# A gated encoder layer on eight cores: in the first block, the second tile's pieces and second turn go ahead of the first tile's z, and its c and h are finished ahead of the first tile's b

## The chip, the cores and the metric

The kernel runs on the eight cores of one Trainium2 chip. Each core takes 2048 of the 16384 tokens (2 sequences of 8192) plus a halo of 32 tokens ahead of them, and computes both layers for them without talking to another core. The metric is the device time of the slowest core, in microseconds.

## The reference, cut to what matters

```python
for l in range(DEPTH):                       # DEPTH = 2
    hn = rmsnorm(x, pre_norm[l])             # x: 1024 channels, float32
    proj = einsum('bsd,dc->bsc', hn, w_in[l])    # 3072 columns
    b_a, c_a, h_a, z_a = four slices of 512;  u_b, z_b = two slices of 512
    y_a = b_a * causal_depthwise_conv3(c_a * h_a, conv_w[l], conv_b[l]) * silu(z_a)
    y_b = multiscale_pool(u_b, w_pool[l], pool_scale[l]) * silu(z_b)
    x = x + rmsnorm(einsum('bsc,cd->bsd', concat([y_a, y_b]), w_out[l]), post_norm[l])
```

`multiscale_pool` is a trailing mean over 2, 4, 8 or 16 tokens minus the input, and a 128 by 128 map for each of four channel groups.

## The kernel before, in words

**Tiles and blocks.** A core's 2080 tokens are cut into five tiles i of 416, 384, 384, 512 and 384 tokens. Channels lie across the 128 partitions, tokens along the free dimension. The projected channels are cut into four blocks j. For a tile and a block TensorE computes six products of 8 matmuls each (eight chunks of the 1024 input channels): c, h, z, b of the convolution and u, z of the pooling. They are the stages AC, AH, AZ, AB, BU and BZ, all issued by `project` (lines L654 and L661). In layer 0 the first two tiles are worked through together, block by block.

**A part of a tile.** A tile comes in parts of 128 tokens. For each part ScalarE squares and sums x (stage PQ, L792) and takes the root (PR, L800 and L803). VectorE multiplies x by the root and the gain into the buffer `xt` (XT, L916). TensorE turns it by eight matmuls with the identity (TR, L688), and VectorE copies the turned part out of PSUM into `xs` (L922). "Turn" below is TR together with this copy. Tile 1 has the parts 0, 1 and 2; the title's second turn is that of part 1, and "second sum" is its PQ and PR.

**Pieces.** In block 0, tile 1's c and h are not computed in one run of matmuls. Stage HC computes one 128-token piece of c, and HH one piece of h (L673), as each part gets turned; AC and AH of tile 1 then compute only the last piece (L661, 128 columns).

**Banks.** Every product, turn and map takes the next of the eight PSUM banks in turn, by its place in the order (`nG`). Before it writes, it waits until the group that had this bank eight places earlier has been copied or multiplied out (`wait_drained`):

```python
if kind == "AC":
    e.wait_ge(c_copied, nA[s])
elif kind == "AH":
    e.wait_ge(ch_done, nA[("AC", l, b, i)])
```

A piece has no place of its own: HC takes the bank of its AC, and HH that of its AH. So the places of tile 1's AC and AH set what HC and HH wait for. A bank that held h is free once VectorE has multiplied it with c (`ch`, L934), one that held c once ScalarE has copied it (`c`, L820).

**The order.** One list of stages, written by hand in `plan_stages`, sets the order on every engine; each engine walks it and does what is its own. A transfer of GpSimd's queue stands in the same list: `due` counts down with every `group`. WP is the product that folds the pooling map into the weights of u (L730, ScalarE copies it, L813). AT is ScalarE's first tap of the convolution (L827) and VectorE's other two (L945). The product with b is L952, and GpSimd's product with silu(z) is L1151.

**Transfers.** SyncE loads x part by part (L582); it issues parts 1 and 2 of tile 1 only when parts 2 and 3 of tile 0 have landed. GpSimd's queue loads the weights of block 0 one product at a time (L1067), each behind a part of x, then the map's operands (L1070, L1076), then block 1's (L1080, L1083).

Of the kernel before, what the change touches and what calls it, by code (L numbers as in the profile page):

```python
# [96 lines left out]
def plan_stages():  # L97
# [10 lines left out]
    def put(*stages):  # L108
        order.extend(stages)

    def group(stage):

        put(stage)
        if stage[0] == "OH" or (stage[0] == "OM" and stage[2] % 2 == 1) or (stage[0] == "OL" and stage[2] % 4 == 3):
            part = (stage[1], stage[2] // (4 if stage[0] == "OL" else 2), stage[3])
            due.append([1, ("OR",) + part])
            due.append([3 if blocks_left else 1, ("OX",) + part])
        for d in due:
            d[0] -= 1
        while any(d[0] <= 0 for d in due):  # L120
            ready = next(d for d in due if d[0] <= 0)
            due.remove(ready)
            put(ready[1])
# [73 lines left out]

    def first_block():

        group(("AC", 0, 0, 0))  # L200
        put(("WM", 0, 8, 0), ("XT", 0, 0, 1), ("TR", 0, 0, 1), ("PQ", 0, 1, 1), ("PR", 0, 1, 1), ("XT", 0, 1, 1))
        group(("AH", 0, 0, 0))
        put(("PQ", 0, 2, 1), ("PR", 0, 2, 1), ("WS", 0, 0, 0), ("HC", 0, 0, 1), ("HH", 0, 0, 1))
        group(("AZ", 0, 0, 0))
        put(("TR", 0, 1, 1), ("XT", 0, 2, 1), ("HC", 0, 1, 1), ("HH", 0, 1, 1))
        put(("WP", 0, 0, 0), ("WP", 0, 0, 1), ("TR", 0, 2, 1), ("AT", 0, 0, 0))
        group(("AB", 0, 0, 0))
        group(("AC", 0, 0, 1))
        group(("AH", 0, 0, 1))
        put(("AT", 0, 0, 1))  # L210
        group(("AZ", 0, 0, 1))
        group(("BU", 0, 0, 0))
        put(*[("UH",) + b for b in following.pop(0)])
        group(("BZ", 0, 0, 0))
        group(("BP", 0, 0, 0))
        group(("BU", 0, 0, 1))
        put(*[("UH",) + b for b in following.pop(0)])
        group(("AB", 0, 0, 1))
        put(("WP", 0, 1, 0), ("WP", 0, 1, 1))
        group(("BZ", 0, 0, 1))  # L220
        group(("BP", 0, 0, 1))
# [20 lines left out]
    out = out_of(0, 0)  # L242
    put(("LX", 0, 0, 2), ("LG", 0, 1, 0))
    first_block()
    for j in range(1, NJ):
        block(0, j, 0, [], third[j - 2] if j >= 2 else [])
# [1006 lines left out]
```

## Time and profile before

| | |
|---|---|
| median of 3 runs | 477.94 us (477.92 to 479.12) |
| the profiled execution | 477.9 us, span of its slowest core (core 3) 476.4 us |
| spans of the eight cores | 475.2 to 476.4 us |
| TensorE busy | 463.4 us (97%), 2698 matmuls |
| VectorE, ScalarE, GpSimd busy | 334.7, 202.6, 187.2 us |
| granted TensorE clock, mean of a core | 0.997 to 1.000 |

A span runs from the first to the last instruction of a core. The profiled execution's own time is 1.5 us above its longest span. Times in rows count from the start of the core's span.

### The profile page before, as it was taken

Reading aid. Unit: us, or ns where it says so; the run is one execution under the profiler, and the core shown is the slowest. Engines: PE = TensorE matmul, PEld = TensorE weight load, DVE = VectorE, ACT = ScalarE, POOL = GpSimd, SP = SyncE. Lnnn points to the kernel's source line nnn. Section 1 sums busy time; section 2 is a strip of 40 time slices with the busy share of each in tenths; the row PEclk is TensorE's granted clock in tenths of the full one; section 3 lists DMA queues with packets and bytes.
Section 4 is the critical chain, followed back from the end, with each engine's and each line's share of the span. In section 5 each row is a group of like instructions: output and inputs, shape, how many; then the busy total and the mean of one; then the engine's idle time right before and its main releaser. Section 6 shows DMA issues by size and latency. Waiting matters only on the chain.

```text
span 476.4 us, 9766 instructions; the slowest of 8 cores (475.2 to 476.4 us)
## 1 busy us (share of the span) xinstructions
PE 463.4 (97%) x2698; PEld 254.1 (53%) x2698; DVE 334.7 (70%) x501; ACT 202.6 (43%) x448; POOL 187.2 (39%) x345
## 2 busy tenths in 40 slices
PE   6799999999999999999999999999999999999995
PEld 4665665555554444555555565555555444455552
DVE  3657577868766776877667778768677577666766
ACT  5743444454434442654444434334443433333335
POOL 3324324555624453453254335425543343232121
PEclk9999999999999999999999999999999999999998
DMA  7999997491101104233989377312321132101114
GB/s 198 206 164 202 202 166 100 106 271 23 23 2 22 23 11 79 29 68 62 158 129 146 63 135 126 63 56 69 88 68 46 22 68 67 44 1 47 45 44 177
DMA packets 37927, 43.09 MB, mean 90 GB/s; under 512 B 29137, under 2 KB 29265, under 8 KB 37362
## 3 DMA queue, kind: packets, MB, share of 16 engines
q0 software_dynamic: 4752, 17.04, 22.9%
q1 hardware_dynamic: 33120, 25.42, 20.9%
q8 instruction: 23, 0.38, 0.3%
q14 instruction: 30, 0.25, 0.2%
q10 hardware_dynamic: 2, 0.00, 0.0%
HBM read 44.23 MB, written 8.39 MB: 110 GB/s over the span
## 4 chain that ended last, share of the span: by engine, by line
PE 95%; DVE 1%; DMA 1%; issue 1%; ACT 1%; DVEq 0%; ACTq 0%
PE bank L661 70%; PE bank L770 23%; DMA x_sb<-x_in 1%; DVE xt L916 1%; PE bank L730 1%; PE bank L688 1%; ACT squares L792 0%; PE bank L673 0%; PE bank L749 0%; PE bank L705 0%; PE bank L699 0%; DVE x_sb L1041 0%; DVE xs L922 0%; DVEq L568 0%; ACT pre L800 0%
## 5 line engine op out<-in xcount | busy, mean ns | idle before, releaser
L661 PE MATMUL bank<-xs,win 128*128 128x384 bf16 (+5 forms) x1920 | 343.1, 336 | 0.0
L661 PEld LDWEIGHTS bank<-xs,win 128*128 128x128 bf16 x1920 | 186.1, 98 | 147.3 <-issue 0.8
L770 PE MATMUL bank<-wout,y 128*128 128x512 bf16 x504 | 117.6, 379 | 0.0
L1151 POOL TENSOR_TENSOR y<-c,sz 128x384 bf16<-128x384 f32 (+2 forms) x40 | 43.5, 1087 | 160.3 <-DVE c L952 118.4
L770 PEld LDWEIGHTS bank<-wout,y 128*128 128x128 bf16 x504 | 49.3, 98 | 55.0
L1020 DVE TENSOR_TENSOR og<-bank,gpost 128x512 f32<-128x512 f32 x63 | 43.1, 688 | 49.9 <-ACT squares L866 49.5
L827 ACT ACTIVATE c<-ch,par_sb 128x384 f32<-128x384 f32 (+2 forms) x40 | 29.2, 729 | 104.3 <-DVE ch L934 104.2
L866 ACT ACTIVATE squares<-bank 128x512 bf16<-128x512 f32 x63 | 37.4, 594 | 81.8 <-PE bank L770 81.7
L945 DVE SCALAR_TENSOR_TENSOR c<-ch,par_sb,c 128x384 f32<-128x384 f32 (+2 forms) x80 | 51.5, 644 | 20.9 <-ACT c L827 15.3
L849 ACT ACTIVATE sz<-bank 128x384 f32<-128x384 f32 (+2 forms) x80 | 39.5, 502 | 15.5 <-PE bank L661 15.2
L916 DVE SCALAR_TENSOR_TENSOR xt<-x_sb,pre,gpre 128x1024 bf16<-128x1024 f32 x32 | 41.0, 1281 | 4.6 <-POOL pre L1096 2.8
L1134 POOL COPY ccarry<-ch 128x2 f32<-128x2 f32 x32 | 18.9, 591 | 62.9 <-DVE ch L934 62.0
L1041 DVE SCALAR_TENSOR_TENSOR x_sb<-og,post,x_sb 128x1024 f32<-128x1024 f32 (+1 forms) x33 | 41.1, 1248 | 2.8 <-ACT post L887 1.5
L969 DVE TENSOR_TENSOR s<-s 128x384 f32<-128x384 f32 (+11 forms) x60 | 37.6, 627 | 6.6 <-DVE s L969 0.5
L969 DVE TENSOR_TENSOR s<-u 128x384 f32<-128x384 f32 (+11 forms) x40 | 24.2, 605 | 21.2 <-ACT u L837 20.6
L837 ACT ACTIVATE u<-bank 128x384 f32<-128x384 f32 (+9 forms) x40 | 20.6, 514 | 38.0 <-PE bank L661 38.0
L792 ACT ACTIVATE squares<-x_sb 128x1024 bf16<-128x1024 f32 x32 | 33.6, 1051 | 4.2 <-DMA x_sb<-x_in 4.2
L981 DVE SCALAR_TENSOR_TENSOR s<-s,u 128x384 f32<-128x384 f32 (+2 forms) x40 | 25.6, 639 | 4.8 <-DVE s L969 0.5
L999 DVE SCALAR_TENSOR_TENSOR y<-s,par_sb,sz 128x384 bf16<-128x384 f32 (+2 forms) x40 | 26.3, 657 | 3.6 <-PE bank L770 3.1
L952 DVE TENSOR_TENSOR c<-c,bank 128x384 f32<-128x384 f32 (+2 forms) x40 | 23.1, 578 | 7.9 <-PE bank L661 7.1
L820 ACT ACTIVATE c<-bank 128x384 f32<-128x384 f32 (+3 forms) x40 | 20.3, 508 | 14.2 <-PE bank L661 13.9
L1096 POOL TENSOR_TENSOR pre<-pre,power 128x1 f32<-128x1 f32 (+1 forms) x27 | 23.5, 869 | 4.3 <-POOL pre L1093 0.4
(74 smaller groups left out, 233.8 us busy)
## 6 DMA issues: line engine op xcount, KB each, us to landing
x_sb<-x_in SPq DMA_DIRECT2D x16, 512.0 KB, 9.6
o<-x_sb SPq DMA_DIRECT2D x15, 512.0 KB, 2.6
win<-w_in POOLq DMA_DIRECT2D x7, 768.0 KB, 13.1
wout<-w_out POOLq DMA_DIRECT2D x4, 1024.0 KB, 24.1
win<-w_in POOLq DMA_DIRECT2D x7, 512.0 KB, 8.9
win<-w_in POOLq DMA_DIRECT2D x5, 256.0 KB, 10.9
og<-w_u POOLq DMA_DIRECT2D x4, 256.0 KB, 14.4
gpost<-gains SPq DMA_DIRECT2D x2, 512.0 KB, 13.2
```

Source lines behind the costliest of these rows:

```text
L661: mm = e.matmul(b[:, f:w], lhsT=win_sb[j][:, q, k, :], rhs=xs_of(l, i)[:, k, f:w], start=(k == 0), stop=(k == KC - 1))
L770: mm = e.matmul(bank[0:rows, :], lhsT=y_of(l, i)[:, k, at:at + rows], rhs=wout_sb[:, h, k, :], start=(k == order[0]), stop=(k == order[-1]))
L792: e.activation(out=squares_sb[0:rows, :], in_=x_of(b, i), func=AF.Square, scale=1.0 / 32, accum_out=pre_sb[0:rows, nPQ[s] - 1, 0:1]).then_ ...
L827: e.activation(out=c_sb[n % 2][:, fo:w], in_=ch_sb[n % 2][:, CH + fo:CH + w], func=AF.Identity, scale=pc(base + PC_CW + 8 + b), bias=pc(ba ...
L849: e.activation(out=sz_sb[n % 3][:, fo:w], in_=bank_of(s)[:, fo:w], func=AF.Silu).then_inc(silu_done, 1)
L866: e.activation(out=squares_sb[0:rows, HALF * (b % 2):HALF * (b % 2) + HALF], in_=bank_of(s)[0:rows, :], func=AF.Square, scale=1.0 / 32, ac ...
L916: e.scalar_tensor_tensor(out=xt_sb[n % 2][0:rows, :], in0=x_of(b, i), scalar=pre_sb[0:rows, q - 1, 2:3], op0=ALU.mult, in1=gpre_sb[0:rows, :],
L945: e.scalar_tensor_tensor(out=c_sb[n % 2][:, fo:w], in0=ch_sb[n % 2][:, tap + fo:tap + w], scalar=pc(base + PC_CW + tap * 4 + b), op0=ALU.mult,
L969: e.tensor_tensor(out=dst[:, at:UH + w], in0=src[:, at:UH + w], in1=src[:, at - h:UH + w - h], op=ALU.add).then_inc(add_done, 1)
L1020: e.tensor_tensor(out=og_sb[n % 2][0:rows, HALF * h:HALF * h + HALF], in0=bank_of(s)[0:rows, :], in1=gpost_sb[0:rows, HALF * h:HALF * h + ...
L1041: e.scalar_tensor_tensor(out=x_of(b, i)[:, cols], in0=og_sb[n % 2][0:rows, cols], scalar=post_sb[0:rows, n - 1, 5:6], op0=ALU.mult, in1=x_ ...
L1151: e.tensor_tensor(out=y_of(l, i)[:, b, fo:w], in0=c_sb[n % 2][:, fo:w], in1=sz_sb[z % 3][:, fo:w], op=ALU.mult).then_inc(ya_done, 1)
```

## The change

It reorders stages of `first_block` and nothing else; each engine issues the same number of instructions. The second sum (PQ, PR of tile 1's part 1) goes ahead of AC. The second turn and the third part's XT go ahead of AZ of tile 0. Tile 1's AC, AH, AT and AZ go ahead of AB of tile 0.

```diff
     def first_block():
 
+        put(("PQ", 0, 1, 1), ("PR", 0, 1, 1))
         group(("AC", 0, 0, 0))
-        put(("WM", 0, 8, 0), ("XT", 0, 0, 1), ("TR", 0, 0, 1), ("PQ", 0, 1, 1), ("PR", 0, 1, 1), ("XT", 0, 1, 1))
+        put(("WM", 0, 8, 0), ("XT", 0, 0, 1), ("TR", 0, 0, 1), ("XT", 0, 1, 1))
         group(("AH", 0, 0, 0))
-        put(("PQ", 0, 2, 1), ("PR", 0, 2, 1), ("WS", 0, 0, 0), ("HC", 0, 0, 1), ("HH", 0, 0, 1))
+        put(("PQ", 0, 2, 1), ("PR", 0, 2, 1), ("WS", 0, 0, 0))
+        put(("HC", 0, 0, 1), ("HH", 0, 0, 1), ("TR", 0, 1, 1), ("XT", 0, 2, 1))
         group(("AZ", 0, 0, 0))
-        put(("TR", 0, 1, 1), ("XT", 0, 2, 1), ("HC", 0, 1, 1), ("HH", 0, 1, 1))
-        put(("WP", 0, 0, 0), ("WP", 0, 0, 1), ("TR", 0, 2, 1), ("AT", 0, 0, 0))
-        group(("AB", 0, 0, 0))
+        put(("HC", 0, 1, 1), ("HH", 0, 1, 1), ("TR", 0, 2, 1))
+        put(("WP", 0, 0, 0), ("WP", 0, 0, 1), ("AT", 0, 0, 0))
         group(("AC", 0, 0, 1))
         group(("AH", 0, 0, 1))
         put(("AT", 0, 0, 1))
         group(("AZ", 0, 0, 1))
+        group(("AB", 0, 0, 0))
         group(("BU", 0, 0, 0))
```

TensorE in the first block, before. `xs0` is tile 0 and `xs1` tile 1; the rows run from AH of tile 0 (402 columns) to the last piece of tile 1's c, and the two 400-column rows are z and b of tile 0.

```order
L661 MATMUL bank6<-xs0,win0 128x402 x8
L673 MATMUL bank5<-xs1,win0 128x128 x8
L673 MATMUL bank6<-xs1,win0 128x128 x8
L661 MATMUL bank7<-xs0,win0 128x400 x8
L688 MATMUL bank0<-ident,xt0 128x128 x8
L673 MATMUL bank5<-xs1,win0 128x128 x8
L673 MATMUL bank6<-xs1,win0 128x128 x8
L730 MATMUL bank1<-wpool,og1 128x128 x4
L730 MATMUL bank2<-wpool,og1 128x128 x4
L688 MATMUL bank3<-ident,xt1 128x128 x8
L661 MATMUL bank4<-xs0,win0 128x400 x8
L661 MATMUL bank5<-xs1,win0 128x128 x8
```

The same place now (the line numbers of the changed kernel are two higher).

```order
L663 MATMUL bank6<-xs0,win0 128x402 x8
L675 MATMUL bank4<-xs1,win0 128x128 x8
L675 MATMUL bank5<-xs1,win0 128x128 x8
L690 MATMUL bank7<-ident,xt0 128x128 x8
L663 MATMUL bank0<-xs0,win0 128x400 x8
L675 MATMUL bank4<-xs1,win0 128x128 x8
L675 MATMUL bank5<-xs1,win0 128x128 x8
L690 MATMUL bank1<-ident,xt1 128x128 x8
L732 MATMUL bank2<-wpool,og1 128x128 x4
L732 MATMUL bank3<-wpool,og1 128x128 x4
L663 MATMUL bank4<-xs1,win0 128x128 x8
L663 MATMUL bank5<-xs1,win0 128x128 x8
```

The pieces of tile 1 go from banks 5 and 6 to banks 4 and 5; bank 6 held h of tile 0, bank 4 its c, bank 5 the turn of tile 1's first part. The second turn stands ahead of z, the third ahead of the map product, and b has left the list (it now stands behind z of tile 1).

ScalarE in the first block, before: from the root of tile 1's first part to the silu of tile 0's z.

```order
L803 ACTIVATE pre<-pre 128x1
L820 ACTIVATE c1<-bank4 128x402
L792 ACTIVATE squares,pre<-x_sb 128x1024
L800 ACTIVATE pre<-pre,eps 128x1
L803 ACTIVATE pre<-pre 128x1
L792 ACTIVATE squares,pre<-x_sb 128x1024
L800 ACTIVATE pre<-pre,eps 128x1
L803 ACTIVATE pre<-pre 128x1
L805 ACTIVATE warm<-ones 128x1
L849 ACTIVATE sz1<-bank7 128x400
```

The same place now.

```order
L805 ACTIVATE pre<-pre 128x1
L794 ACTIVATE squares,pre<-x_sb 128x1024
L802 ACTIVATE pre<-pre,eps 128x1
L805 ACTIVATE pre<-pre 128x1
L822 ACTIVATE c1<-bank4 128x402
L794 ACTIVATE squares,pre<-x_sb 128x1024
L802 ACTIVATE pre<-pre,eps 128x1
L805 ACTIVATE pre<-pre 128x1
L807 ACTIVATE warm<-ones 128x1
L851 ACTIVATE sz1<-bank0 128x400
```

The copy of c now stands behind the second sum and its root.

VectorE in the first block, before: from the copy of the third turn to the first sum of the pooling.

```order
L922 COPY xs1<-bank3 128x8x128
L945 SCALAR_TENSOR_TENSOR c1<-ch1,par_sb,c1 128x400 x2
L952 TENSOR_TENSOR c1<-c1,bank4 128x400
L934 TENSOR_TENSOR ch0<-c0,bank6 128x384
L945 SCALAR_TENSOR_TENSOR c0<-ch0,par_sb,c0 128x384 x2
L969 TENSOR_TENSOR s0<-u1 128x400
```

The same place now.

```order
L924 COPY xs1<-bank1 128x8x128
L947 SCALAR_TENSOR_TENSOR c1<-ch1,par_sb,c1 128x400 x2
L936 TENSOR_TENSOR ch0<-c0,bank5 128x384
L947 SCALAR_TENSOR_TENSOR c0<-ch0,par_sb,c0 128x384 x2
L954 TENSOR_TENSOR c1<-c1,bank7 128x400
L971 TENSOR_TENSOR s0<-u1 128x400
```

The product with b of tile 0 now stands behind tile 1's c·h and its two taps.

## Rows read from the trace of the kernel before

**Rows 1.** The page: span, and the chain that ended last.
```profile
span 476.4 us, 9766 instructions; the slowest of 8 cores (475.2 to 476.4 us)
PE 95%; DVE 1%; DMA 1%; issue 1%; ACT 1%; DVEq 0%; ACTq 0%
```

**Rows 2.** Busy time of each engine, core 3, from 27.66 to 457 us.
```profile
core 3: us, PE busy (x) PEld busy (x) DVE busy (x) ACT busy (x) POOL busy (x), PEclk, DMA share, GB/s
27.66:457.00 429.34, 429.34 (x2436) 232.45 (x2434) 309.91 (x471) 177.40 (x388) 175.96 (x315) 1.00 0.42 83
```

**Rows 3.** Timeline of TensorE, core 3 (start, length, operation, idle before and releaser).
```profile
18.54 0.61 PE L688 MATMUL bank<-ident,xt 128*128 128x128 bf16 x8 [0.36 <-DVE xt L916]
19.19 1.52 PE L661 MATMUL bank<-xs,win 128*128 128x402 bf16 x8
20.54 0.61 PE L673 MATMUL bank<-xs,win 128*128 128x128 bf16 x8
22.31 0.61 PE L673 MATMUL bank<-xs,win 128*128 128x128 bf16 x8 [1.16 <-DVE ch L934]
22.75 1.52 PE L661 MATMUL bank<-xs,win 128*128 128x400 bf16 x8
...
25.87 1.05 PE L673 MATMUL bank<-xs,win 128*128 128x128 bf16 x16 [1.15 <-DVE xs L922]
...
27.66 9.02 PE L661 MATMUL bank<-xs,win 128*128 128x400 bf16 x64
36.52 0.61 PE L730 MATMUL bank<-wpool,og 128*128 128x128 bf16 x8
```

**Rows 4.** Timeline of VectorE, core 3.
```profile
17.11 1.28 DVE L916 SCALAR_TENSOR_TENSOR xt<-x_sb,pre,gpre 128x1024 bf16<-128x1024 f32 x1 [0.45 <-ACT pre L803]
19.26 0.69 DVE L922 COPY xs<-bank 128x1024 bf16<-128x1024 bf16 x1 [0.86 <-PE bank L688]
...
24.82 0.69 DVE L922 COPY xs<-bank 128x1024 bf16<-128x1024 bf16 x1 [2.66 <-PE bank L688]
25.43 1.27 DVE L916 SCALAR_TENSOR_TENSOR xt<-x_sb,pre,gpre 128x1024 bf16<-128x1024 f32 x1
...
34.40 0.56 DVE L969 TENSOR_TENSOR s<-u 128x400 f32<-128x400 f32 x1
```

**Rows 5.** Timeline of ScalarE, core 3.
```profile
16.67 0.20 ACT L803 ACTIVATE pre<-pre 128x1 f32<-128x1 f32 x1
17.83 0.51 ACT L820 ACTIVATE c<-bank 128x402 f32<-128x402 f32 x1 [0.96 <-PE bank L661]
```

**Rows 6.** GpSimd's queue, core 3: issue of the z weights, and its time to landing.
```profile
10.65 0.53 POOL L1067 DMA_DIRECT2D win<-w_in  x1 [0.87 <-DMA x_sb<-x_in]
win<-w_in POOLq DMA_DIRECT2D x1, 256.0 KB, 10.9
```

**Rows 7.** The same of the map's weights.
```profile
11.69 0.55 POOL L1070 DMA_DIRECT2D wpool<-w_pool  x1
wpool<-w_pool POOLq DMA_DIRECT2D x1, 32.0 KB, 12.7
```

**Rows 8.** The same of block 1's weights for z, z and b.
```profile
14.80 0.60 POOL L1083 DMA_DIRECT2D win<-w_in  x1
win<-w_in POOLq DMA_DIRECT2D x1, 768.0 KB, 24.8
```

**Rows 9.** Span and clock of core 5.
```profile
core 5: 475.8 us, clock 0.998
```

**Rows 10.** Timelines of core 5.
```profile
18.55 1.52 PE L661 MATMUL bank<-xs,win 128*128 128x402 bf16 x8
18.82 0.69 DVE L922 COPY xs<-bank 128x1024 bf16<-128x1024 bf16 x1 [0.86 <-PE bank L688]
21.11 1.06 ACT L792 ACTIVATE squares<-x_sb 128x1024 bf16<-128x1024 f32 x1 [1.66 <-DMA x_sb<-x_in]
22.74 0.20 ACT L803 ACTIVATE pre<-pre 128x1 f32<-128x1 f32 x1
26.96 9.02 PE L661 MATMUL bank<-xs,win 128*128 128x400 bf16 x64
```

## The prediction

> **What bounds the kernel now.** I read the page first: the chain that ended last is 95% TensorE over a span of 476.4 us [rows 1]. The busy times by stretch say where TensorE has room: from 27.66 to 457 us it is busy in all of 429.34 us, at a granted clock of 1.00 [rows 2]. So a shift of the work at 27.66 moves the end by as much, if nothing new stops it behind. What is left to gain lies ahead of 27.66. TensorE's timeline shows two holes there. The first piece of tile 1's h starts at 22.31, after 1.16 us idle, released by VectorE's product c·h; the pieces of the second part start at 25.87, after 1.15 us idle, released by VectorE's copy of the turned part [rows 3]. All cores show this pair of holes; I show cores 3 (the slowest) and 5.
>
> One length of the timeline has to be read with care: 8 matmuls of 128 columns are printed as 0.61 us, but the next ones start 0.44 us later (22.31 to 22.75). Likewise 402 columns are 1.35 us from start to start (19.19 to 20.54) [rows 3]. I take 0.44 and 1.35 as what a group costs.
>
> **The first hole: whose bank.** The piece of h now takes the bank that held h of tile 0, so it needs c·h. After the change it takes that of the first turn, which VectorE has copied out at 19.26 + 0.69 = 19.95 [rows 4], ahead of 20.54. The piece of c takes the bank of tile 0's c. Its copy is moved behind the second sum: ScalarE is free at 16.67 + 0.20 = 16.87, sum and root take 1.83 us (core 5: 21.11 to 22.74 + 0.20), so the copy runs from 18.70 to about 19.2 instead of 17.83 to 18.34 [rows 5, 10]. It too is done before 20.54. Both pieces then run at 20.54 and 20.98, and the next instruction can start at 21.42.
>
> **The second turn.** Its x·root (XT) starts behind the first turn's copy, 0.61 us after it (24.82 to 25.43): 19.87. The root is there at 18.70. XT takes 1.28 us, and a turn follows its end by 0.15 us (17.11 + 1.28 to 18.54): 21.30 [rows 3, 4]. TensorE is free at 21.42, so the turn runs at 21.42 without a wait. z follows at 21.86. Its weights were issued at 10.65 and landed 10.9 us later, at 21.55 [rows 6], so they cost nothing, with 0.3 us to spare. z ends its turn at 23.21.
>
> VectorE's copy starts 0.72 us after the turn's start (18.54 to 19.26), and matmuls follow its end by 0.36 us (24.82 + 0.69 to 25.87) [rows 3, 4]: 21.42 + 0.72 + 0.69 + 0.36 = 23.19. The pieces of part 2 therefore find their input at 23.21: the second hole closes, covered by z, with nothing to spare. They run until 24.09.
>
> **The third turn: a new hole.** Its XT follows the second copy: 22.14 + 0.61 + 1.28 = 24.03, turn at 24.18 (0.09 us idle). The map product follows at 24.62; its weights landed at 11.69 + 12.7 = 24.39 [rows 7]. It ends at 25.06. Then comes the last piece of c, which needs the third part's copy: 24.18 + 0.72 + 0.69 + 0.36 = 25.95. That is 0.89 us idle. Before, b of tile 0 stood between the third turn and this piece and covered the wait; without that cover the new order pays for it here.
>
> **The sum, core 3.** The four groups that follow (b of tile 0; last pieces of c and h, and z, of tile 1) are the same in both orders. They began at 27.66 [rows 3] and would begin at 25.95: 1.7 us earlier. Checked by holes: about 2.6 us of starts without work go (22.31 − 20.98, and the same again at 25.87), 0.98 us come.
>
> **The sum over the cores.** The metric is the slowest core, and they do not gain alike. Core 5 got its third part of x late: ScalarE's sum of it started at 21.11 after waiting on the load, and its root is there at 22.94 [rows 10]. Now this delays nothing. After the change XT can start only at 22.94 + 0.24 (16.87 to 17.11 on core 3) = 23.18, against 18.82 + 0.61 + 1.28 + 0.15 + 0.72 + 0.61 = 22.2 by VectorE's own order. So the turn starts at 23.18 + 1.28 + 0.15 = 24.61 and the last piece at 24.61 + 1.77 = 26.38, against 26.96 [rows 4, 5, 10]: core 5 gains 0.6 us and ends at 475.8 − 0.6 = 475.2 us [rows 9]. Core 3 ends at 474.7. By the same steps I get 1.3 to 1.6 us for the other six, which end at 474.7 or earlier. The slowest core is then core 5 at 475.2, 1.2 us below 476.4. The profiled run is 477.9, 1.5 us above its span and within 0.1 us of the median, so I forecast **476.7 us**.
>
> **What lies behind.** VectorE's product with b moves behind tile 1's c·h and taps, and GpSimd's product and the next weight loads (L1076, L1080, L1083) queue behind it. All five VectorE operations are over before 34.40 already now [rows 4], and b's bank is next wanted after the second map product, at 36.52 − 1.7 = 34.8 [rows 3]. GpSimd's copies of tile 1's carried c·h now stand ahead of its product, not behind. I cost both at nothing: the loads behind that product are block 2's, wanted after the twelve products of block 1, some 16 us on. In the other direction the reordering can gain no more than the 2.6 us of the holes.
>
> At one place a rule speaks against this change. Core 5's ScalarE stood still for 1.66 us on the load of x, and everything behind it with it [rows 10]. The Trainium skill ("TensorE: Matmul & The Clock Gate", section "Architectural detail: the array is 16× 32×32, not 1× 128×128") says that ScalarE's queue is strictly first in, first out, and the trace agrees. By that rule a late second part of x would hold the copy of c; a queue that let the copy past would not. With the landing of this trace the sum is 1.7 us on core 3 by either.
>
> **The rivals.**
> (A) *The third part of x is late on no core.* Then all cores gain 1.3 to 1.7, and the slowest, core 3, ends at 474.7: 476.2 us. For it: in this trace it is one core of eight. Against: the metric takes the worst of eight each time.
> (B) *A transfer sets the pace in other places,* and most of the gain is given back. z's weights have 0.3 us to spare, the map's 0.2 [rows 6, 7]. Block 1's weights land at 14.80 + 24.8 = 39.6 [rows 8]; block 1's z of the pooling, the first product that needs them, starts four groups behind the map product: an estimate of 36.52 + 0.44 + 4 × 1.35 = 42.4, and 40.7 after the change: 1.1 us to spare. If one of them is 0.5 to 1 us later, 477.1 to 477.7. "DMA: Bandwidth & Descriptors" of the Trainium skill (section "Issuing engines are not separate DMA queues") says that loads from all queues share the same 16 engines and interleave; by that rule asking earlier makes nothing land earlier, and the trace has nothing against it.
> (C) *Slower: the third part of x lands later still.* A core's span after is its landing + 0.01 + 1.83 + 0.24 + 1.28 + 0.15 + 1.77 + (475.8 − 26.96 = 448.84), that is landing + 454.1. At 22.3 it reaches today's 476.4, at 23.7 it is 1.4 us slower (479.4), where the old order, whose XT comes at 24 to 25, would hardly feel it. Against: the latest landing seen is 21.1.
> (D) *More than this:* the new hole is shorter than worked out, or core 3's lead is not used up: 475.6 to 476.1 us.
>
> **How the numbers follow.** A measurement of this kernel tells about 0.3% from no change, 1.43 us, so "faster" begins at 476.5. The forecast (476.4 to 477.0) has 0.41, A (476.1 to 476.4) 0.26, B 0.20, D 0.08, C and anything else slower 0.05. Of the forecast a fifth lies below 476.5: faster 0.42, the rest within 0.3% is 0.53, slower 0.05. The range takes the forecast, A, most of D and most of B: 475.9 to 477.5.
>
> **What would show it.** Right: the piece of h follows that of c within 0.5 us; the pieces of part 2 follow z with no idle; the last piece of c waits 0.7 to 1.1 us on L924's copy; TensorE busy without a break from there; the core with the latest third sum (L794) gains least and ends last. Wrong: idle ahead of z (weights), a wait on L822's copy ahead of the first piece of c, a hole near 40 us ahead of block 1's z, or a clock below 1.00 there.

## The result and the profile after

The changed kernel takes **476.76 us** (median of 14 runs, 476.17 to 478.41), the kernel before 477.94 us in the same comparison. The ratio is 0.9977 with a 95% interval of 0.9966 to 0.9987: 1.1 us faster, clear of no change, but less than the 0.3% that the prediction set as its bound for "faster". 476.7 us was forecast. In some executions of these kernels the cores of one die show a lower granted clock and the kernel takes 7 to 20% longer; the medians, means and ratios here leave those out.

Each execution also gives the span of all eight cores. Their mean over the eight cores went from 475.7 us (the mean of 99 executions of the kernel before, taken with the experiments below) to 474.4 us (14 executions): 1.3 us. The slowest core went from a mean of 476.6 to one of 475.5 us.

The page of the changed kernel, span and chain:

```profile
span 476.8 us, 9766 instructions; the slowest of 8 cores (473.4 to 476.8 us)
PE 94%; DMA 2%; DVE 1%; ACT 1%; issue 1%; DVEq 0%; SPq 0%; ACTq 0%
```

This profiled execution is the slowest of the 14 (478.41 us), and one core makes it so. The spans of cores 3 and 5 in it:

```profile
core 3: 474.2 us, clock 0.997
...
core 5: 476.8 us, clock 0.995
```

Core 3 was on time and shows the change itself. The timeline of its TensorE, which answers to [rows 3]:

```profile
18.16 0.61 PE L690 MATMUL bank<-ident,xt 128*128 128x128 bf16 x8 [0.64 <-DVE xt L918]
18.65 1.52 PE L663 MATMUL bank<-xs,win 128*128 128x402 bf16 x8
20.01 1.06 PE L675 MATMUL bank<-xs,win 128*128 128x128 bf16 x16
20.90 0.61 PE L690 MATMUL bank<-ident,xt 128*128 128x128 bf16 x8
21.35 1.52 PE L663 MATMUL bank<-xs,win 128*128 128x400 bf16 x8
22.70 1.06 PE L675 MATMUL bank<-xs,win 128*128 128x128 bf16 x16
23.76 0.61 PE L690 MATMUL bank<-ident,xt 128*128 128x128 bf16 x8
24.20 0.70 PE L732 MATMUL bank<-wpool,og 128*128 128x128 bf16 x8
25.52 9.02 PE L663 MATMUL bank<-xs,win 128*128 128x128 bf16 x64 [0.61 <-DVE xs L924]
34.38 0.61 PE L732 MATMUL bank<-wpool,og 128*128 128x128 bf16 x8
```

Both holes of [rows 3] are gone: the 16 matmuls of the first pieces run in one go, and so do those of part 2 behind z. One new hole of 0.61 us stands ahead of the last piece of c, released by VectorE's copy. From the first turn to the last piece are 25.52 − 18.16 = 7.36 us, and to the second map product 16.22 us. Before, core 3 took 36.52 − 18.54 = 17.98 us to that product [rows 3]. Of the 1.76 us between them 0.16 are not the change's: h followed the first turn by 19.19 − 18.54 = 0.65 us before and by 0.49 now.

VectorE, core 3, answering to [rows 4]:

```profile
18.87 0.69 DVE L924 COPY xs<-bank 128x1024 bf16<-128x1024 bf16 x1 [0.86 <-PE bank L690]
19.48 1.27 DVE L918 SCALAR_TENSOR_TENSOR xt<-x_sb,pre,gpre 128x1024 bf16<-128x1024 f32 x1
...
21.62 0.69 DVE L924 COPY xs<-bank 128x1024 bf16<-128x1024 bf16 x1 [0.38 <-PE bank L690]
22.23 1.28 DVE L918 SCALAR_TENSOR_TENSOR xt<-x_sb,pre,gpre 128x1024 bf16<-128x1024 f32 x1
24.47 0.69 DVE L924 COPY xs<-bank 128x1024 bf16<-128x1024 bf16 x1 [0.97 <-PE bank L690]
...
30.67 0.56 DVE L954 TENSOR_TENSOR c<-c,bank 128x400 f32<-128x400 f32 x1
31.36 0.57 DVE L971 TENSOR_TENSOR s<-u 128x400 f32<-128x400 f32 x1
```

The chain copy, XT, turn, copy sets the pace: each part's XT starts 0.61 us behind the start of the copy of the part before it. The product with b ends at 30.67 + 0.56 = 31.23, 3 us ahead of 34.38, the map product behind which its bank is wanted next.

ScalarE, core 3, answering to [rows 5]: the end of the second part's root, the copy of c, the third sum.

```profile
18.43 0.20 ACT L805 ACTIVATE pre<-pre 128x1 f32<-128x1 f32 x1
18.54 0.49 ACT L822 ACTIVATE c<-bank 128x402 f32<-128x402 f32 x1
19.29 1.06 ACT L794 ACTIVATE squares<-x_sb 128x1024 bf16<-128x1024 f32 x1 [0.26 <-DMA x_sb<-x_in]
```

The copy of c ends at 19.03, a microsecond ahead of the first piece at 20.01.

Busy time from the last piece on, core 3, answering to [rows 2]:

```profile
core 3: us, PE busy (x) PEld busy (x) DVE busy (x) ACT busy (x) POOL busy (x), PEclk, DMA share, GB/s
25.52:455.00 429.48, 429.48 (x2433) 232.52 (x2434) 309.86 (x470) 177.02 (x387) 175.27 (x314) 1.00 0.44 83
```

TensorE has no idle time there, at a granted clock of 1.00, so nothing is given back in that stretch. From the first of the four groups to the end core 3 takes 474.2 − 25.52 = 448.7 us, against 476.4 − 27.66 = 448.7 before.

Core 5 of the same execution (ScalarE's sum of tile 0's third part, then TensorE's turn of it, then the last piece of c):

```profile
11.72 1.06 ACT L794 ACTIVATE squares<-x_sb 128x1024 bf16<-128x1024 f32 x1 [2.11 <-DMA x_sb<-x_in]
```
```profile
15.23 1.01 PE L690 MATMUL bank<-ident,xt 128*128 128x128 bf16 x8 [2.78 <-DVE xt L918]
...
28.11 2.19 PE L663 MATMUL bank<-xs,win 128*128 128x128 bf16 x23 [0.61 <-DVE xs L924]
```

It is late before the changed part begins: a part of tile 0's x landed late, and the turn of it started after 2.78 us idle. From there on it runs as core 3 does, with the same 0.61 us hole; 476.8 − 28.11 is again 448.7 us.

### The profile page after: what moved, and what is told of

It reads as the page before. It is cut to its first block, busy times and chain, and to the rows that moved or that the text cites. A ratio compares the mean times of both kernels' runs of the same rounds, so it can differ in the third digit from the quotient of the medians.

```text
span 476.8 us, 9766 instructions; the slowest of 8 cores (473.4 to 476.8 us)
## 1 busy us (share of the span) xinstructions
PE 464.1 (97%) x2698; PEld 255.0 (53%) x2698; DVE 335.1 (70%) x501; ACT 202.8 (43%) x448; POOL 187.1 (39%) x345
## 4 chain that ended last, share of the span: by engine, by line
PE 94%; DMA 2%; DVE 1%; ACT 1%; issue 1%; DVEq 0%; SPq 0%; ACTq 0%
PE bank L663 69%; PE bank L772 23%; DMA x_sb<-x_in 2%; PE bank L732 1%; PE bank L690 1%; DVE xt L918 1%; ACT squares L794 0%; PE bank L675 0%; PE bank L751 0%; PE bank L707 0%; SPq L584 0%; DVE x_sb L1043 0%; DVE xs L924 0%; DVEq L570 0%; ACT pre L802 0%
```

## The experiments

Three theories were told apart. **Theory 1**, the prediction's: the pieces' new bank closes the first hole, the place of the second turn closes the second, and b was the cover of the third turn. **Theory 2**: only the bank counts. **Theory 3** came up after the profile: the first hole had been hiding late weights of h. The edit of "b behind z alone" is made to the kernel before; the edits of the late loads are made to both kernels, one at a time; all others are made to the changed kernel.

### b behind z alone

```diff
         group(("AZ", 0, 0, 0))
         put(("TR", 0, 1, 1), ("XT", 0, 2, 1), ("HC", 0, 1, 1), ("HH", 0, 1, 1))
         put(("WP", 0, 0, 0), ("WP", 0, 0, 1), ("TR", 0, 2, 1), ("AT", 0, 0, 0))
-        group(("AB", 0, 0, 0))
...
         group(("AZ", 0, 0, 1))
+        group(("AB", 0, 0, 0))
```

> The order of before, with one part of the change alone: b of tile 0 behind z of tile 1, so that the pieces of tile 1's c and h take the banks of tile 0's c and of the first turn. The second turn stays behind z and the second sum behind c's copy. Theory 1 (the bank opens the first hole, the place of the turns the second, and b was the cover of the third turn): the first hole of 1.16 us goes, the second stays at about 1.3 us, and a third of 1.3 us opens ahead of the last piece of c, which waits for the copy of the third turn. Net within 0.3 us of before, ratio 0.999 to 1.001. Theory 2 (the bank is what the change wins by, and the turns' places matter little): 1.2 us less than before, ratio 0.9975.

Measured: 478.17 us, ratio 1.0005 (0.9994 to 1.0015). TensorE of its core 0: z, the pieces of part 2, the last pieces.

```profile
21.64 1.51 PE L661 MATMUL bank<-xs,win 128*128 128x400 bf16 x8
...
24.76 1.05 PE L673 MATMUL bank<-xs,win 128*128 128x128 bf16 x16 [1.16 <-DVE xs L922]
...
27.86 9.02 PE L661 MATMUL bank<-xs,win 128*128 128x128 bf16 x64 [1.16 <-DVE xs L922]
```

The first hole went, and one of the same length opened ahead of the last piece, on every core. The new bank alone moves a wait and wins nothing: Theory 2 falls.

### The turns and the sum, with b kept ahead

```diff
         put(("WP", 0, 0, 0), ("WP", 0, 0, 1), ("AT", 0, 0, 0))
+        group(("AB", 0, 0, 0))
         group(("AC", 0, 0, 1))
         group(("AH", 0, 0, 1))
         put(("AT", 0, 0, 1))
         group(("AZ", 0, 0, 1))
-        group(("AB", 0, 0, 0))
```

> The other part alone: second sum, second turn and third turn as in the change, but b of tile 0 stays ahead of tile 1's last pieces, so the piece of h keeps the bank of tile 0's h and waits for c*h. Theory 1: the first hole shrinks to about 0.8 us (c*h starts 0.3 to 0.5 us earlier, because its XT does), the second hole goes, the third turn stays covered by b; b itself may wait for its weights, which landed at 23.8 to 26.8 us. Per core 1.2 to 1.6 us less than before, the same as the full change within 0.3 us: ratio 0.997. Theory 2: the first hole of 1.2 us stays, so that at most 1.3 us of the second is won, and less where b's weights are late: ratio 0.998 to 0.999.

Measured: 476.80 us, ratio 0.9968 (0.9953 to 0.9983); mean of the cores 474.5 us, against 474.4 for the full change. TensorE of its core 6: the first piece of h, the pieces of part 2, b.

```profile
22.18 0.61 PE L675 MATMUL bank<-xs,win 128*128 128x128 bf16 x8 [0.82 <-DVE ch L936]
...
24.42 1.06 PE L675 MATMUL bank<-xs,win 128*128 128x128 bf16 x16
...
26.48 9.02 PE L663 MATMUL bank<-xs,win 128*128 128x400 bf16 x64
```

One hole of 0.82 us is left ahead of the first piece of h in place of the change's 0.61 ahead of the last piece. So the whole gain of the change is to be had by moving the turns, within the 0.1 us that the means tell apart; moving b besides only chooses where the remaining hole stands.

### The second sum back behind the copy of c

```diff
-        put(("PQ", 0, 1, 1), ("PR", 0, 1, 1))
         group(("AC", 0, 0, 0))
-        put(("WM", 0, 8, 0), ("XT", 0, 0, 1), ("TR", 0, 0, 1), ("XT", 0, 1, 1))
+        put(("WM", 0, 8, 0), ("XT", 0, 0, 1), ("TR", 0, 0, 1), ("PQ", 0, 1, 1), ("PR", 0, 1, 1), ("XT", 0, 1, 1))
```

> The change with its last part undone: the second sum stands behind the copy of c again. Theory 1: the second part's XT starts 0.2 to 0.5 us later, and the turn behind it, z and everything to the last piece of c with it: 0.2 to 0.5 us more than the change, ratio to before 0.998. Theory 2 (the sum has room): the same as the change, and no idle time ahead of the second turn.

Measured: 476.7 us, ratio 0.9975 (0.9958 to 0.9993). The second turn on its core 0 now waits:

```profile
21.50 0.61 PE L689 MATMUL bank<-ident,xt 128*128 128x128 bf16 x8 [0.17 <-DVE xt L917]
```

Six cores wait 0.17 us there and a seventh, late from the start, 0.97 us; from the first turn to the last piece core 0 takes 26.11 − 18.47 = 7.64 us, 0.3 more than the change. The times can't tell it: the mean of the cores is 474.5 us (standard error 0.06), 0.1 above the change. So the sum's part is at most 0.3 us, and only the profile shows it.

### The kernel before, again

> The kernel of before, unchanged, for the spans of its eight cores in many executions. If the slowest core is set by lateness that the old order hides and the new one does not (a late third part of x), the distance between the slowest and the mean of the eight cores is smaller here than in the changed kernel, where it was 1.1 us in 14 executions (474.4 mean, 475.5 mean of the slowest). If it is set by what comes ahead of the changed part (first x, weights of c and h), the distance is the same 1.0 to 1.2 us in both, and the mean of the cores and the slowest both differ by 1.4 to 1.6 us.

Measured: 477.89 us, ratio 0.9996 (0.9985 to 1.0006). Mean of the cores 475.7, mean of the slowest 476.3 us in 11 executions. The distance from mean to slowest was 0.7 us here and 0.7 to 1.0 in the other groups of the kernel before, against 1.1 (standard error 0.2) in the changed kernel. The two readings of the expectation are not told apart by this.

### A later third part of x, in both orders

SyncE issues the third part of tile 1's x only once tile 1's first part has landed.

```diff
                             if i == 1 and p > 0:
-                                e.wait_ge(d_x[0][p + 1], 16)
+                                e.wait_ge(*((d_x[1][0], 16) if p == 2 else (d_x[0][p + 1], 16)))
```

> The order of before; only SyncE's issue of tile 1's third part of x waits for tile 1's first part instead of tile 0's last, so it is issued some 2.6 us later and lands near 22 instead of 19.2 to 21.1 us. Theory 1 (the old order has room of more than 1 us for this part, the new one little): the same as before, ratio 0.999 to 1.001. If the old order had no more room than the new one: 0.5 to 1.5 us slower.

> The changed kernel with the same later issue of tile 1's third part of x. Theory 1: a core's span is the landing + 454.1 us, so a landing near 22 gives spans of 475.5 to 476.5 and takes back 1.0 to 1.8 us of the change's gain: 477.5 to 478.3, ratio 1.000. The idle time ahead of the third turn grows to 1.5 to 2.5 us, released by VectorE's XT, and that ahead of the last piece of c stays at 0.6. Theory 2 (this part has room): 476.8, as the change.

Measured: in the old order 477.83 us, ratio 0.9995 (0.9982 to 1.0008), mean of the cores 475.7 us, as without the edit. On its core 1 the third sum started at 22.20, and the third turn did not wait:

```profile
22.20 1.06 ACT L792 ACTIVATE squares<-x_sb 128x1024 bf16<-128x1024 f32 x1 [1.71 <-DMA x_sb<-x_in]
```
```profile
27.53 0.61 PE L688 MATMUL bank<-ident,xt 128*128 128x128 bf16 x8
```

In the new order 478.8 us (10 executions, 476.55 to 480.06), ratio 1.0004 (0.9988 to 1.0020), mean of the cores 475.3 us, 0.9 more than the change. ScalarE's third sum, TensorE and the span of core 3 in the new order:

```profile
21.70 1.06 ACT L794 ACTIVATE squares<-x_sb 128x1024 bf16<-128x1024 f32 x1 [1.69 <-DMA x_sb<-x_in]
```
```profile
20.15 1.05 PE L675 MATMUL bank<-xs,win 128*128 128x128 bf16 x16 [0.22 <-ACT c L822]
...
25.31 0.61 PE L690 MATMUL bank<-ident,xt 128*128 128x128 bf16 x8 [1.17 <-DVE xt L918]
...
27.07 3.20 PE L663 MATMUL bank<-xs,win 128*128 128x128 bf16 x29 [0.61 <-DVE xs L924]
```
```profile
core 3: 475.8 us, clock 0.997
```

The landing held the sum until 21.70, and 21.70 + 454.1 = 475.8 is this core's span: the prediction's formula to a tenth. The turn stood 1.17 us, the hole ahead of the last piece kept its 0.61. The old order did not feel the same edit. So rival C is a real mechanism: the change uses up the room that this load had. Two sizes were missed. The median is 0.5 us above the expected range, with the executions scattered over 3.5 us. And the third turn stood 0.4 to 1.3 us on seven cores, less than the 1.5 to 2.5 expected.

The second part was late here too, and the copy of c with it: the first piece waited 0.22 us for it. The second sum had waited 1.48 us for its load, until 17.78, and the copy of c behind it ran only at 19.52. That is the head of the queue holding what stands behind, as the Trainium skill has it ("TensorE: Matmul & The Clock Gate", section "Architectural detail: the array is 16× 32×32, not 1× 128×128"); on core 3 of the changed kernel there was a microsecond of room.

### b as the cover, and the banks kept

b goes between the third turn and the last pieces, the map product is split around c and h, and b's weights are loaded two places earlier.

```diff
-        put(("HC", 0, 1, 1), ("HH", 0, 1, 1), ("TR", 0, 2, 1))
-        put(("WP", 0, 0, 0), ("WP", 0, 0, 1), ("AT", 0, 0, 0))
+        put(("HC", 0, 1, 1), ("HH", 0, 1, 1), ("TR", 0, 2, 1), ("AT", 0, 0, 0))
+        group(("AB", 0, 0, 0))
+        put(("WP", 0, 0, 0))
         group(("AC", 0, 0, 1))
         group(("AH", 0, 0, 1))
-        put(("AT", 0, 0, 1))
+        put(("WP", 0, 0, 1), ("AT", 0, 0, 1))
         group(("AZ", 0, 0, 1))
-        group(("AB", 0, 0, 0))
...
-    put(("LQ", 0, Q_C, 0), ("LQ", 0, Q_H, 0), ("LQ", 0, Q_Z, 0), ("LU", 0, 0, 0), ("LP", 0, 0, 0), ("LQ", 0, Q_B, 0),
+    put(("LQ", 0, Q_C, 0), ("LQ", 0, Q_H, 0), ("LQ", 0, Q_Z, 0), ("LQ", 0, Q_B, 0), ("LU", 0, 0, 0), ("LP", 0, 0, 0),
```

> The change with b of tile 0 as the cover of the third turn, without giving up the banks: the stages behind the third turn are b, first half of the map product, tile 1's last pieces of c and h, second half of the map product, z. b's weights are loaded ahead of the map's operands. ScalarE's first tap goes ahead of the map's copies. Theory 1: the 0.61 us idle (0.88 us of starts) ahead of the last piece of c goes, 0.9 us less than the change: spans near 473.6 for most cores, 475.9 us, ratio to before 0.9955. Rival: the map product, whose operands now land a place later, or the map's copy by ScalarE ahead of u takes the hole's place, and the time is that of the change, 476.8.

Measured: **475.78 us** (6 runs), ratio 0.9952 (0.9938 to 0.9966); mean of the cores 473.6 us. TensorE of core 1 from the third turn on:

```profile
24.61 0.61 PE L690 MATMUL bank<-ident,xt 128*128 128x128 bf16 x8
25.06 1.52 PE L663 MATMUL bank<-xs,win 128*128 128x400 bf16 x8
26.41 0.39 PE L732 MATMUL bank<-wpool,og 128*128 128x128 bf16 x4
26.64 1.06 PE L663 MATMUL bank<-xs,win 128*128 128x128 bf16 x16
27.53 0.39 PE L732 MATMUL bank<-wpool,og 128*128 128x128 bf16 x4
27.75 6.78 PE L663 MATMUL bank<-xs,win 128*128 128x384 bf16 x40
```

No row carries an idle time. b runs while VectorE copies the third turn, and one half of the map product ahead of c and one behind h keep c and h on banks 4 and 5. No core waits ahead of the last piece of c. On two early cores the third turn itself waits for its XT, because the third part of x came late; on core 4 its sum had stood 1.13 us on the load:

```profile
23.60 0.61 PE L690 MATMUL bank<-ident,xt 128*128 128x128 bf16 x8 [0.61 <-DVE xt L918]
```

> The same kernel as e7, for more executions: ratio to before 0.9955 within 0.001, mean of the eight cores 473.6 us, the slowest 474.4 on the mean.

Measured: 475.79 us (9 executions), ratio 0.9958 (0.9943 to 0.9972); mean of the cores 473.6, mean of the slowest 474.4 us, both as in the run before. It beats the changed kernel by 0.8 us on the mean of the cores, close to the 0.9 that the hole costs. One load bears on it: in this profile z of tile 0 waited for its weights by 1.2 to 1.3 us on cores 3 and 4, the two slowest. Core 3:

```profile
22.76 1.51 PE L663 MATMUL bank<-xs,win 128*128 128x400 bf16 x8 [1.22 <-DMA win<-w_in]
```

> The same order, but the loads in the order of before: b's weights behind the map's operands. They landed at 23.8 to 26.8 us in the trace of before, and b wants them at about 24.2. Theory 1: TensorE waits 0 to 2.5 us on this load ahead of b, most on the slowest core, so it is slower than the run with the loads swapped by 1 to 2 us, and not faster than the change: 476.8 to 477.5. Rival: the loads' places do not matter to their landing (the engines are shared), and both runs are the same.

Measured, with the loads in the old order: 476.61 us, ratio 0.9974 (0.9960 to 0.9989), mean of the cores 474.3 us. b on core 3:

```profile
25.89 1.51 PE L663 MATMUL bank<-xs,win 128*128 128x400 bf16 x8 [0.82 <-DMA win<-w_in]
```

TensorE waits here for b's weights, on five of eight cores by 0.3 to 0.8 us. With the load moved along it waited on none of the sixteen cores of the two profiles. The load's place is worth 0.7 us on the mean of the cores, less than the 1 to 2 us expected; without it the order is only 0.2 us better than the change. The rival that the load's place does not matter falls.

### Late weights of h, in both orders

```diff
                         elif b == Q_H:
-                            e.wait_ge(d_x[0][2], 16)
+                            e.wait_ge(d_x[0][3], 16)
```

> The order of before; GpSimd's queue issues the weights of h one part of x later (behind tile 0's last part instead of the one before), about 1 us later, and so they land about 1 us later, near 19.5 to 20. Theory 3 (formed after the profiles of the change: the first hole hides a late load of h's weights, because TensorE waits there for c*h anyway): h starts up to 1 us later, but the hole ahead of the first piece of h shrinks from 1.1 to 0.4 us or so, and the cores lose 0.3 to 0.6 us. If the hole hides nothing: the cores lose as much as h starts later, and the hole stays at 1.1 us.

> The changed kernel with the same later issue of h's weights. Theory 3: nothing hides the lateness now, so the cores lose all of it, 0.8 to 1.3 us on their mean (474.4 before this edit), and the change's gain over the kernel with the same late load shrinks from 1.3 to about 0.7 us on the mean of the cores. If late weights cost both orders alike, the mean of the cores stays 1.3 us below that of the old order with late weights.

Measured: old order 477.9 us, ratio 1.0009 (0.9993 to 1.0024); new order 476.77 us, ratio 0.9978 (0.9963 to 0.9993). The means of the cores, 475.8 and 474.6 us, rose by 0.1 and 0.2 (standard error of each difference 0.1 or less), far less than expected. Both sizes were missed: in either profile h waited more than 0.2 us for its weights on only four of the eight cores. The mechanism shows on single cores. Core 1 in the old order (first turn, h, first piece of h, pieces of part 2):

```profile
17.41 0.61 PE L688 MATMUL bank<-ident,xt 128*128 128x128 bf16 x8 [0.64 <-DVE xt L916]
19.05 1.52 PE L661 MATMUL bank<-xs,win 128*128 128x402 bf16 x8 [1.03 <-DMA win<-w_in]
...
21.40 0.61 PE L673 MATMUL bank<-xs,win 128*128 128x128 bf16 x8 [0.38 <-DVE ch L934]
...
24.96 1.05 PE L673 MATMUL bank<-xs,win 128*128 128x128 bf16 x16 [1.16 <-DVE xs L922]
```

h follows the turn by 1.64 us instead of 0.44, so it is 1.2 late; the hole shrank from 1.1 to 0.38, and part 2 comes 7.55 us behind the turn against 7.08 on core 5, whose weights were in time. 0.5 of 1.2 us was lost. Core 0 in the new order:

```profile
17.11 0.61 PE L690 MATMUL bank<-ident,xt 128*128 128x128 bf16 x8 [0.49 <-DVE xt L918]
18.82 1.52 PE L663 MATMUL bank<-xs,win 128*128 128x402 bf16 x8 [1.11 <-DMA win<-w_in]
...
25.69 2.52 PE L663 MATMUL bank<-xs,win 128*128 128x128 bf16 x25 [0.61 <-DVE xs L924]
```

h is 1.27 us late, and the last piece comes 8.58 us behind the turn against 7.36 on core 3 of the changed kernel: 1.2 of 1.27 us was lost. On these cores the first hole did hide part of a late load, and nothing does now. On the mean of the cores it is not shown: the two rises differ by 0.1 us, no more than their error.

## Why the prediction was right, and where not

**The holes.** Right. Both closed, by the bank and by the turn's place, and a hole opened ahead of the last piece of c. Forecast for it: 0.89 us of starts; measured 25.52 − (24.20 + 0.44) = 0.88. The row prints 0.61 idle, below the 0.7 to 1.1 us that the prediction gave as its sign: it gave the loss of starts, while the printed idle begins where the map product's printed 0.70 us end, 0.26 us past the 0.44 that it costs.

**The step lengths.** Right to 0.1 us. The second turn followed h by 20.90 − 18.65 = 2.25 us (forecast 2.23), and the copy of c started 0.11 us behind the start of the root.

**z, the map product and block 1's weights.** Right in the changed kernel's profile, as a near thing: z waited for its weights on no core, and no hole near 40 us opened. Core 4 stood 0.27 us ahead of the map product (the row names no releaser), and core 3 of the kernel with the sum behind the copy stood 0.72 us there, on w_pool: the 0.2 us to spare were not always enough, but the hole behind the map product took that up. Nor were z's 0.3 us: in the run with b as the cover and the loads kept, whose order is the change's up to the third turn, z waited 0.58 us for its weights on core 4. So rival B's first step is real on single cores. Its other step, that asking earlier makes nothing land earlier, is not borne out: b, asked for two places earlier, was waited for on no core of the two profiles, against five cores of eight with the loads kept.

**The sum per core.** Forecast 1.3 to 1.7 us where no load is late. Measured 1.3 us on the mean of the cores; from the first turn to the second map product core 5 took 35.82 − 18.11 = 17.7 us before and 16.2 after, 1.5 less.

**The sum over the cores failed as told.** "The slowest core is then core 5 at 475.2", because of its late third part of x. In the profiled execution the slowest was indeed core 5, at 476.8, but for another reason: a part of tile 0's x was late, ahead of the change. Its third sum started last of all, at 21.53, but had not waited for the load. TensorE of no core in that profile waited more than 0.2 us ahead of the third turn. The later third part shows that this part can set the pace. At its usual landing it did hold the third turn for 0.35 to 0.61 us on four cores of the three runs with b as the cover, but none of them was the slowest of its eight. So the forecast of 1.2 us for the slowest core (1.1 by the ratio) came out partly by luck: the per-core gain was 1.3, the slowest core lies about a microsecond above the mean either way, and the core named for the reason named did not set it. The distance from mean to slowest was 1.1 us after (standard error 0.2) and 0.9 before (0.06, over 99 executions), so it is open whether it grew at all. In the changed kernel's profile core 5 was held by an early part of x, and core 7, the second slowest, stood 1.02 us for the weights of c and 0.97 us for those of h.

**What lies behind.** Right: the product with b, moved behind tile 1's c·h and two taps, ended 3 us before its bank was wanted, and TensorE was busy without a break from the last piece to 455 us, as far as the stretch was read; from there to the end of the span nothing was lost either, as the 448.7 us before and after show.

## What to carry to other kernels

When a piece of work is moved out from between a producer and its consumer, ask what it covered: moving b alone only carried a hole of 1.16 us from one place to another, and keeping it as the cover while shifting the bank count by half a map product gained 0.8 us more. Where work is moved earlier, its load may have to move with it: here that was worth 0.7 us. Where the metric is that of the slowest core, judge by the mean of all cores as well: over 14 executions its standard error was 0.04 us here, against 0.19 us for the slowest core.

## What the runs showed of the hardware

A part's XT, turn and copy form a chain of 3.2 us from XT to the first matmul on its result: 1.28 + 0.15 + 0.72 + 0.69 + 0.36 us, the same to 0.1 us on core 3 before and after the change. 0.36 us from the end of VectorE's copy to the matmul is more than twice the 0.15 us from XT to its turn; why is open.
